# Router picks by a replacing operation, the last tile's modulation and routing moved, and the first list product ahead of the bias sums

**Trace summary.** How to read it: one execution, slowest core, us unless ns; L and a number is a source line. 1 busy time by engine, 2 the same in 40 slices (tenths; PEclk the granted TensorE clock), 3 DMA queues, 4 the chain that set the end, 5 groups by cost and what they waited for, 6 DMA issues and landing times.

```text
span 2400.4 us, 44718 instructions
## 1 busy us (share of the span) xinstructions
PE 2281.7 (95%) x17232; PEld 1906.6 (79%) x17233; DVE 1077.8 (45%) x2772; ACT 447.7 (19%) x906; POOL 246.5 (10%) x337
## 2 busy tenths in 40 slices
PE   6999998999966999999999999999999999999994
PEld 3444466667755898989999999999999999999993
DVE  6499337663665444445434343333333223333222
ACT  2110013551111212121211211111111111111012
POOL 3000000001000111111111111010010000000002
PEclk9999998999987999999999999999999999999997
DMA  9732000002219999999999999887887777767734
GB/s 307 235 106 87 18 1 1 1 2 82 88 44 323 327 327 320 331 317 328 317 304 313 299 310 302 271 252 239 260 261 225 224 225 228 228 208 230 236 84 154
DMA packets 467203, 505.12 MB, mean 210 GB/s; under 512 B 19400, under 2 KB 452248, under 8 KB 467128
## 3 DMA queue, kind: packets, MB, share of 16 engines
q1 hardware_dynamic: 445792, 467.69, 60.6%
q0 software_dynamic: 19216, 35.32, 6.0%
q10 hardware_dynamic: 2120, 1.04, 0.2%
HBM read 491.38 MB, written 47.19 MB: 224 GB/s over the span
## 4 chain that ended last, share of the span: by engine, by line
PE 90%; DVE 4%; SPq 3%; DMA 2%; issue 1%; POOL 0%; ACTq 0%; POOLq 0%; ACT 0%; DVEq 0%
PE bank L1202 50%; PE wide L1525 17%; PE wide L1202 10%; PE bank L1525 4%; PE wide L1491 2%; PE wide L1339 2%; PE bank L1366 1%; SPq L377 1%; PE bank L1381 1%; SPq L356 1%; PE bank L1236 1%; DVE arena L879 1%; DMA ring<-in_w_ada 1%; PE bank L1398 0%; DVE arena L944 0%
## 5 line engine op out<-in xcount | busy, mean ns | idle before, releaser
L1202 PE MATMUL bank<-arena,ring 128*128 128x128 f32 (+6 forms) x8448 | 1173.1, 301 | 2.4 <-ACT arena L712 1.6
L1202 PEld LDWEIGHTS bank<-arena,ring 128*128 128x128 f32 x8448 | 1101.5, 191 | 68.3 <-issue 67.2
L1525 PE MATMUL wide<-ring,arena 128*32 128x256 f32 (+1 forms) x3200 | 421.8, 383 | 0.0
L1525 PEld LDWEIGHTS wide<-ring,arena 128*32 128x32 f32 (+1 forms) x3200 | 332.2, 148 | 74.9 <-issue 5.3
L1160 DVE TENSOR_SCALAR arena<-bank,bias_e 128x256 f32<-128x256 f32 x256 | 123.7, 483 | 536.9 <-PE bank L1202 536.6
L729 ACT ACTIVATE arena<-arena 128x256 f32<-128x256 f32 x256 | 106.6, 416 | 1238.1 <-DVE arena L1160 1238.1
L1121 DVE SCALAR_TENSOR_TENSOR arena<-wide,here,arena 128x512 f32<-128x512 f32 (+3 forms) x91 | 58.7, 645 | 368.4 <-PE wide L1525 368.0
L523 POOL TENSOR_TENSOR settled<-minus_half 1x1 f32<-1x1 f32 x99 | 18.4, 185 | 1386.8 <-DVE arena L1121 860.5
L819 DVE SCALAR_TENSOR_TENSOR arena<-arena,conv_cols 128x1024 f32<-128x1024 f32 x120 | 154.2, 1285 | 4.3
L712 ACT ACTIVATE arena<-wide,ada,scale 128x256 f32<-128x256 f32 x264 | 126.9, 561 | 132.4 <-PE wide L1491 132.4
L1162 DVE TENSOR_SCALAR arena<-bank,bias_e 128x256 f32<-128x256 f32 x256 | 121.5, 475 | 0.0
(11 more groups left out here) (275 smaller groups left out, 1440.0 us busy)
## 6 DMA issues: line engine op xcount, KB each, us to landing
ring<-in_w_gu SPq DMA_DIRECT2D x256, 1024.0 KB, 7.7
ring<-in_w_down SPq DMA_DIRECT2D x128, 1024.0 KB, 5.6
ring<-in_w_ada SPq DMA_DIRECT2D x24, 1024.0 KB, 11.3
ring<-in_w_in SPq DMA_DIRECT2D x10, 1024.0 KB, 8.2
arena<-in_x SPq DMA_DIRECT2D x16, 512.0 KB, 5.6
ring<-in_w_out SPq DMA_DIRECT2D x4, 1024.0 KB, 5.2
xn_rows<-arena SPq DMA_DIRECT2D x8, 512.0 KB, 2.6
sum_rows<-arena SPq DMA_DIRECT2D x8, 512.0 KB, 2.6
```

The costliest lines, as they stand in the source:

```text
L1202: ins = M.matmul(ps, w, m, start=i == 0, stop=i == len(pairs) - 1)
L1525: ins = M.matmul(ps[bank_q][at:at + m, col:col + PIECE], actT[:, k, token:token + m], w[:, k, :], start=k == 0, stop=k == FT - 1)
```

**Starting point.**

| what | value |
|---|---|
| median of three runs | 2402.75 us |
| the profiled execution: its own time, its span | 2402.19 us, 2400.4 us |
| TensorE busy | 2281.7 us (95% of the span) |
| VectorE busy | 1077.8 us (45%) |
| ScalarE busy | 447.7 us (19%) |
| chain that ended last: TensorE, VectorE, SyncE's DMA queue, other DMA | 90%, 4%, 3%, 2% |
| read from HBM, written to HBM | 491.38 MB, 47.19 MB |
| mean granted TensorE clock | 0.978 |

**Reference program.**

```python
h2 = modulate(rms_norm(x, g_ffn[l]), sh2, sc2)
x = x + gt2 * routed_ffn(h2, w_router[l], b_router[l], w_gu[l], b_gu[l], w_down[l], b_down[l])
...
logits = hf.astype(F32) @ w_router.astype(F32) + b_router.astype(F32)
top_val, top_idx = lax.top_k(logits, TOP_K)
gates = jax.nn.softmax(top_val, axis=-1)
...
counts = jnp.bincount(e_flat, length=N_EXPERTS).astype(jnp.int32)
...
gate = jnp.minimum(gu[:, :D_FF], SWIGLU_LIMIT)
up = jnp.clip(gu[:, D_FF:], -SWIGLU_LIMIT, SWIGLU_LIMIT)
act = (up + 1.0) * (gate * jax.nn.sigmoid(SWIGLU_ALPHA * gate))
return act @ w_down[e] + b_down[e]
```

**Change tried.**

`route` no longer finds the indices of the top four and compares them with a row of numbers four times. It sets the last four of the eight sorted maxima to -3e38, lets one match-and-replace write -3e38 over the four picked logits, and takes the picks as the places where the result differs. ScalarE computes, besides the exponentials of the top four and their sum, those of all 32 logits; the gates are these times the reciprocal times the picks. The picks and the running count are signalled ahead of the gates, which get a semaphore of their own.

The last tile's modulation moves, on ScalarE and VectorE, ahead of the routing of the tile before it, and on TensorE its logits move ahead of that tile's place, gate and bias products. The last tile's transposed gates are copied and its places written only behind the table of visits; its bias product moves behind the first list product, and `read_list(0)` ahead of both remaining `sum_up`.

```diff
@@ -56,6 +56,7 @@
 VISITS = NE + MORE
 GROUP = 16
 NEVER = 8192.0
+LOWEST = -3.0e38
 RING = 12
 RING1 = 8
 BIG = 1e30
@@ -226,10 +227,8 @@
         iota_b = sb("iota_b", [P, SLOTS], BF16)
         logit = sb("logit", [P, NE])
         top = sb("top", [P, 2, 8])
-        top_i = sb("top_i", [P, 8], U32)
-        top_f = sb("top_f", [P, 8])
+        exp_l = sb("exp_l", [P, NE])
         top_e = sb("top_e", [P, 2, 8])
-        gate4 = sb("gate4", [P, TOPK])
         hit = sb("hit", [P, NE])
         picked = sb("picked", [P, 2, NE])
         picked_b = sb("picked_b", [P, 2, NE], BF16)
@@ -276,7 +275,7 @@
             scored_a scored_b score_masked exped prob_turned probT_act probT_dve weighed_a weighed_b
             spread_m_made total_r_made total_turned total_copied total_spread attn_made
             b_down_loaded mixed mix_read x1_made ssq2_made rstd2_made xn_made xn_turned h2_low h2_high
-            logits_summed top_made exp4_made picked_made gatesT_made bd_summed bd_read acc_made
+            logits_summed top_made exp4_made picked_made gates_made gatesT_made bd_summed bd_read acc_made
             placed counted settles blanks_made tables_ready more_ready zeros_made
             list_made list_summed gather_ready gathered_a gathered_b x2_turned x2_made
             pair_summed g_made pair_read t_made s_made act_made y_summed y_made
@@ -686,23 +685,28 @@
                     copy_total(p // QT)
 
 
+            def modulate(t):
+                act.wait_ge(S["xn_turned"], t + 1)
+                for k in range(KD // 2):
+                    ins = A.activation(h2T[t % 2][:, k, :], wide[1][:, k * P:(k + 1) * P], ACT.Identity, scale=scale2[:, k:k + 1],
+                                       bias=mod2[:, k:k + 1])
+                ins.then_inc(S["h2_low"], 1)
+
             for t in range(TT + 1):
-                if t >= 1:
-                    b = (t - 1) % 2
-                    act.wait_ge(S["xn_turned"], t)
-                    for k in range(KD // 2):
-                        ins = A.activation(h2T[b][:, k, :], wide[1][:, k * P:(k + 1) * P], ACT.Identity, scale=scale2[:, k:k + 1],
-                                           bias=mod2[:, k:k + 1])
-                    ins.then_inc(S["h2_low"], 1)
+                if 1 <= t < TT:
+                    modulate(t - 1)
                 if t < TT:
                     act.wait_ge(S["x1_made"], t + 1)
                     if t >= 1:
                         act.wait_ge(S["ssq2_made"], t)
                     A.activation(square, x1[t % 3], ACT.Square, accum_out=ssq2[:, t:t + 1]).then_inc(S["ssq2_made"], 1)
+                if t == TT - 1:
+                    modulate(t)
                 if t >= 1:
+                    b = (t - 1) % 2
                     act.wait_ge(S["top_made"], t)
-                    A.activation(top_e[:, b, 0:TOPK], top[:, b, 0:TOPK], ACT.Exp, bias=top_e[:, b, 4:5],
-                                 accum_out=top_e[:, b, 5:6]).then_inc(S["exp4_made"], 1)
+                    A.activation(top_e[:, b, 0:TOPK], top[:, b, 0:TOPK], ACT.Exp, bias=top_e[:, b, 4:5], accum_out=top_e[:, b, 5:6])
+                    A.activation(exp_l[:, :], logit[:, :], ACT.Exp, bias=top_e[:, b, 4:5]).then_inc(S["exp4_made"], 1)
 
             def turn_x(n, tiles):
 
@@ -963,28 +967,23 @@
                 link(V.tensor_tensor(logit[:, :], bank[0][:, 0:NE], br[:, :], ALU.add))
                 link(V.max(out=top[:, b, :], in_=logit[:, :]))
                 V.tensor_scalar(top_e[:, b, 4:5], top[:, b, 0:1], -1.0, None, ALU.mult).then_inc(S["top_made"], 1)
-                link(V.max_index(out=top_i[:, :], in_max=top[:, b, :], in_values=logit[:, :]))
-                link(V.tensor_copy(top_f[:, :], top_i[:, :]))
+                link(V.memset(top[:, b, TOPK:8], LOWEST))
+                link(V.match_replace(out=hit[:, :], in_to_replace=top[:, b, :], in_values=logit[:, :], imm_value=LOWEST))
+                link(V.tensor_tensor(picked[:, b, :], hit[:, :], logit[:, :], ALU.not_equal))
+                V.tensor_copy(picked_b[:, b, :], picked[:, b, :])
+                V.tensor_copy(so_far_b[:, b, :], so_far[:, :]).then_inc(S["picked_made"], 1)
+                link(V.tensor_tensor(so_far[:, :], so_far[:, :], picked[:, b, :], ALU.add))
+                if t == TT - 1:
+                    V.tensor_copy(so_far_b[:, 0, :], so_far[:, :]).then_inc(S["picked_made"], 1)
                 dve.wait_ge(S["exp4_made"], t + 1)
                 link(V.reciprocal(top_e[:, b, 6:7], top_e[:, b, 5:6]))
-                link(V.tensor_scalar(gate4[:, :], top_e[:, b, 0:TOPK], top_e[:, b, 6:7], None, ALU.mult))
-                for k in range(TOPK):
-                    link(V.tensor_scalar(hit[:, :], iota_f[:, :], top_f[:, k:k + 1], None, ALU.is_equal))
-                    if k == 0:
-                        link(V.tensor_scalar(gates[:, t, :], hit[:, :], gate4[:, 0:1], None, ALU.mult))
-                        link(V.tensor_copy(picked[:, b, :], hit[:, :]))
-                    else:
-                        link(V.scalar_tensor_tensor(out=gates[:, t, :], in0=hit[:, :], scalar=gate4[:, k:k + 1], in1=gates[:, t, :],
-                                                    op0=ALU.mult, op1=ALU.add))
-                        link(V.tensor_tensor(picked[:, b, :], picked[:, b, :], hit[:, :], ALU.add))
+                link(V.scalar_tensor_tensor(out=gates[:, t, :], in0=exp_l[:, :], scalar=top_e[:, b, 6:7], in1=picked[:, b, :],
+                                            op0=ALU.mult, op1=ALU.mult))
                 link(V.tensor_copy(g_cols[:, t, :, 3], gates[:, t, :]))
                 link(V.tensor_tensor(g_rest[:, t, :], gates[:, t, :], g_cols[:, t, :, 3], ALU.subtract))
                 link(V.tensor_copy(g_cols[:, t, :, 4], g_rest[:, t, :]))
                 link(V.tensor_tensor(g_rest[:, t, :], g_rest[:, t, :], g_cols[:, t, :, 4], ALU.subtract))
-                V.tensor_copy(g_cols[:, t, :, 5], g_rest[:, t, :])
-                V.tensor_copy(picked_b[:, b, :], picked[:, b, :])
-                V.tensor_copy(so_far_b[:, b, :], so_far[:, :]).then_inc(S["picked_made"], 1)
-                link(V.tensor_tensor(so_far[:, :], so_far[:, :], picked[:, b, :], ALU.add))
+                V.tensor_copy(g_cols[:, t, :, 5], g_rest[:, t, :]).then_inc(S["gates_made"], 1)
 
             def copy_gates(t):
                 dve.wait_ge(S["placed"], t + 1)
@@ -1013,15 +1012,15 @@
             for t in range(TT + 2):
                 if 1 <= t < TT:
                     normalise_rows(t - 1)
-                if t >= 2:
+                if 2 <= t <= TT:
                     copy_gates(t - 2)
                 if t < TT:
                     weigh_mix(t)
-                if 1 <= t <= TT:
+                if 1 <= t < TT:
                     modulate(t - 1)
                 if t < TT:
                     residual(t)
-                if t >= 2:
+                if 2 <= t <= TT:
                     enlist(t - 2)
                 if 2 <= t < TT:
                     sum_up(t - 2)
@@ -1029,10 +1028,9 @@
                     dve.wait_ge(S["consts_made"], 2)
                 if t == TT - 1:
                     normalise_rows(t)
+                    modulate(t)
                 if 1 <= t <= TT:
                     route(t - 1)
-                if t == TT:
-                    V.tensor_copy(so_far_b[:, 0, :], so_far[:, :]).then_inc(S["picked_made"], 1)
 
             dve.wait_ge(S["counted"], 1)
             link(V.tensor_copy(cnt[:, :], bank[0][:, 0:NE]))
@@ -1134,9 +1132,11 @@
                 dve.wait_ge(S["t_made"], v * FT + (j + 1))
                 V.tensor_tensor(actT[:, j, :], t_buf[:, j % 2, :], s_buf[:, j % 2, :], ALU.mult).then_inc(S["act_made"], 1)
 
+            copy_gates(TT - 1)
+            enlist(TT - 1)
             write_list(0)
+            read_list(0)
             sum_up(TT - 2)
-            read_list(0)
             sum_up(TT - 1)
             more_visits()
             for ps in bank:
@@ -1432,6 +1432,23 @@
                     ins = M.transpose(wide[1][:, k * P:(k + 1) * P], xn1[:, k * P:(k + 1) * P], ident[:, :])
                 ins.then_inc(S["xn_turned"], 1)
 
+            def logits(s):
+                pe.wait_ge(S["h2_low"], s + 1)
+                pe.wait_ge(S["h2_high"], s + 1)
+                if s >= 1:
+                    pe.wait_ge(S["top_made"], s)
+                product(bank[0][:, 0:P].rearrange("p (c e) -> p c e", c=P // NE),
+                        ((h2T[s % 2][:, k, :], wr[:, k, :].unsqueeze(1).to_broadcast([P, P // NE, NE])) for k in range(KD))).then_inc(S["logits_summed"], 1)
+
+            def bias_sums(s):
+                pe.wait_ge(S["gatesT_made"], s + 1)
+                pe.wait_ge(S["b_down_loaded"], 32)
+                if s >= 1:
+                    pe.wait_ge(S["bd_read"], 2 * s)
+                for h in range(2):
+                    rows_h = slice(h * NE, (h + 1) * NE)
```

(31 more changed lines are left out.)

**Effect.** New time over old: 0.9959, so close to no change.

The changed kernel takes 2392.55 us (median of six runs, 2391.39 to 2394.44) against 2402.47 us for the kernel before: 9.9 us or 0.41% less, a ratio of 0.9959 with an interval of 0.9946 to 0.9972.

A forecast was written before the change was run, and what follows sets the result against it. The tiles were taken as TensorE-bound, the tail's serial chain to the table of visits as what counts: 4.6 + 4.5 = 9.1 us earlier, or 10; with about 9.3, 2402.75 - 9.3 = 2393.4 us, range 2391.2 to 2396.2.

The forecast's parts named there:

- The table 9.1 us earlier: Tail after the last tile: last routing starts 4.6 us earlier, counts follow 4.5 us sooner, so the table comes 9.1 us earlier.
- The alternative with the logits at the high clock: Last tile's logits on TensorE: at the high clock they take 2.02 us, and the table comes 10 us earlier.
- Everything behind the table shifts by about 9.3 us: Weight stream, stores, second gather and all later work move with the table, by about 9.3 us.
- the two cases: Table of visits 9.1 us earlier with logits at 3.35 us, or 10 us earlier with logits at 2.02 us.
- The routing, 3.2 us instead of 6.3, and the counts copied 3.2 us after its start: Last routing on VectorE: about eleven small operations go, 3.2 us instead of 6.3; counts copied after 3.2 us instead of 7.65.
- The eight tiles, no change: Tiles are bound by TensorE; VectorE already waits about 5.5 us per tile, so shorter routing changes nothing there.
- The earlier list, nothing: List product ahead of the bias brings the first gather another 2 to 3 us forward, which is not paid out.
- The second gather waits for the last stores of the sums behind the weights, and this decides when the second visit begins: Between the visits: stores land at 767.0 us behind twelve weight pieces, a stream that moves only with the table.
- TensorE idles longer ahead of the second visit: While the second gather waits for the stores, TensorE, already idle 4.8 us there, idles longer.
- The strongest way to slower, the low clock through the whole first visit: First visit's 29.1 us of matmuls cost 19 us more, ending near 2405 us; chance of slower 0.03.

**Why the prediction was right, and which of its steps missed.**

The forecast was 2393.4 us, 9.3 us less; measured were 2392.55 us, 9.9 us less. The main cause is the one that it named. The table of visits, behind which the weight loads and then the last stores of the sums are queued, was ready 8.0 us sooner after the last normalised rows had been stored (16.86 us instead of 24.88). With the new routing alone that span was 5.48 us shorter and the kernel took 2394.81 us; with the new order of the last tile and of the first list and the old routing it was 2.63 us shorter and the kernel took 2397.85 us. That the total came out so near is in part luck, as the next two points show.

- *The table 9.1 us earlier (the last routing starts 4.6 us earlier, the counts follow it 4.5 us sooner).* Measured were 8.45 us. The last routing started 4.1 us earlier, not 4.6. The term that was mis-sized is TensorE's work in front of it, by its clock: the forecast left the last tile's transposes at full clock and their logits at 3.35 us, and they ran at a granted clock of 0.50 and took 0.88 and 0.41 us more. A part of this was hidden: the last normalised rows were stored 0.43 us earlier, which was not forecast, and from the end of the logits to the routing it took 1.29 us instead of 1.55. The alternative with the logits at the high clock did not come about; it was put at 10 us, where the forecast's own terms give 9.1 + 3.35 - 2.02 = 10.4.
- *Everything behind the table shifts by about 9.3 us.* This figure was no sum, only a value between the two cases. The second visit started 9.60 us earlier, 1.15 us more than the table, and the forecast had no term for that. From the issue of the first weight piece to the landing of the last stores it took 42.79 us instead of 43.31, the rows of the second gather took 6.18 us instead of 6.62, and the 64 matmuls behind the second list's transposes 5.40 us instead of 5.61. No run shows what shortened these three. So a tail that gained too little and a stretch behind it that gained unforeseen nearly cancelled.
- *The routing, 3.2 us instead of 6.3, and the counts copied 3.2 us after its start.* The routing took 3.4 us instead of 6.2, and the copy came 3.29 us after its start instead of 7.65. What went were instructions, not data: each of the 32-element operations takes about 0.2 us, and 11 per tile are gone. The Trainium skill, page "VectorE: DVE Perf Modes", section "The TRN2 errata — SBUF-src ops pay a fixed extra latency per instruction", says that an operation pays a fixed cost per instruction, so that many small tiles pay it each time. Its formula for a float32 tensor_tensor add, (N + 151) / 0.96 ns, stated there for 512 and 2048 elements, gives an estimate of 191 ns for 32 elements; the not-equal here took 0.19 us, so the trace agrees.
- *The eight tiles, no change.* This step missed: a term put at nothing was 0.8 us. From the start of the second tile's projection to the store of the last normalised rows the kernel took 137.39 us before and 136.57 now, 0.82 us less. It is not the routing, as forecast: the kernel took 136.56 us there with the new routing alone, and 136.59 with the old routing and the new order. Both have TensorE's place products ahead of the gate products. The first weight load of the place products now starts before the projection ends (668.79 us, with the gate products at 669.14), and the logits of that tile follow the gate products by 3.25 us instead of 3.44: VectorE's copy of the gates starts 0.46 us behind the gate products instead of 0.60, and the logits, which waited for VectorE's modulation, now wait for ScalarE's. So the products' order is the likely cause; no run put it back alone.
- *The earlier list, nothing.* Held: the first gather came 2.6 us further forward than the table, and this was not paid out. With the list and the sums put back in their old order the kernel took 2391.12 us, which the spread of the runs does not tell from 2392.55. In its profile the second visit started 2.4 us sooner after the last normalised rows were stored: TensorE idled 1.46 us ahead of the second list's transposes instead of 5.12 and kept its clock (granted 1.00 instead of 0.66). Only with the second gather taken from behind the stores did the earlier list count: 2384.24 us with it, 2387.54 without.
- *The second gather waits for the last stores of the sums behind the weights, and this decides when the second visit begins.* Held. The stores landed 9.0 us earlier, the second visit started 9.6 us earlier. With the second gather taken from behind the stores the second visit started 7.36 us sooner still after the last normalised rows were stored, and the kernel took 2384.24 us.
- *TensorE idles longer ahead of the second visit.* Only 0.3 us longer (5.12 instead of 4.82), though the first visit started 11.1 us earlier: its first 128 matmuls took 15.93 us instead of 14.55, beginning at the low clock (granted 0.50 from 734 to 737 us).
- *The strongest way to slower, the low clock through the whole first visit.* It did not come: the first visit's first 128 matmuls took 1.4 us more, at the cost of idle time alone, and the next 128 took 14.54 us as before.

**What to carry to other kernels.**

Find the queue entry that ends a stage, and count a change only as far as it moves what that entry waits for: here the table moved the stores of the sums, and the earlier list moved nothing until the gather no longer waited for them. A step finished early in front of such a wait can lose time, because TensorE then stands idle and starts again at the low clock (here 2.4 us by two profiles, less than the runs' spread). In a serial chain of small VectorE operations count instructions, not elements.

**What the runs showed of the hardware.**

- After an idle stretch of 5.12 us the second list's transposes and the 64 matmuls behind them took 1.11 and 5.40 us, after 1.46 us 0.66 and 3.66 us and after none 0.60 and 3.66 us, with the same instructions (granted clock 0.66 over 770 to 777 us in the first case and 1.00 in the second): about 2.2 us for the low level (1.2 GHz) ahead of the return to the high one (2.4 GHz). The price did not grow with the idle time: after 3.83 us (the new routing alone), 4.82 (the kernel before) and 5.17 (the new order with the old routing) the 64 matmuls took 6.00, 5.61 and 5.73 us. The Trainium skill, page "TensorE: Matmul & The Clock Gate", section "Part 1: The HAM clock gate", says that the throttled state is the default and activity releases it; these rows agree.
- What made the clock fall ahead of the last tile's transposes stays open. With idle times of 3.45 us (kernel before, granted clock 1.00) and 3.49 us (changed kernel and all five variants of it, transposes of 1.97 us) the idle time does not tell the two apart. In the changed kernel the clock fell within the idle stretch (granted 0.93 from 692.0 to 696.9 us, against 1.00 in the kernel before). Neither the new routing nor the new order of the last tile is needed for it, since the kernel with either alone shows it. One thing that the six kernels share against the one before is that the place products stand ahead of the gate products. That this is the cause is not shown: there is one profile of each kernel, and no run put that order back.
